# Weight tiles stored as a bf16 copy in DRAM at their first use and loaded from it afterwards

## The chip, the cores and the metric

The kernel runs on the 8 cores of one Trainium2 chip. Each core takes half of one of the four sequences (4096 tokens, with a halo of 128 before them) and computes them without any exchange with the others. The metric is the device time of the slowest core in microseconds, as the median of several executions.

## What is computed

One decoder layer on x of shape (4, 8192, 1024): two SwiGLU FFNs (width 2816) with a mixer and a cross-attention between them. Inputs and weights are float32.

```python
h = h + 0.5 * swiglu(rms_norm(h, g_ffn1), w_ffn1_in, w_ffn1_out)
u = rms_norm(h, g_mix)
q, k, v, gate_b, gate_c, xc = split(u @ w_mix_in)        # q, k with rotary positions
attn = sliding_window_attention(q, k, v, sinks)          # window 128, 8 heads of q, 2 of k and v
conv = gate_b * causal_depthwise_conv3(gate_c * xc)
h = h + concat(rms_norm(attn), rms_norm(conv)) @ w_mix_out
h = h + memory_cross_attention(rms_norm(h, g_xattn), rms_norm(mem, g_mem), w_xq, w_xkv, w_xo)
h = h + 0.5 * swiglu(rms_norm(h, g_ffn2), w_ffn2_in, w_ffn2_out)
return rms_norm(h, g_final)
```

## The kernel before

Every engine runs a program of its own, written by hand; they meet only at semaphores. The order comes from `plan()`. A slot is one FFN unit on TensorE: a chain of 8 matmuls of 128x512 for a gate or up projection ("g", "u"), or of 11 for a block of the output projection ("o"). `JOBS` (line 154) lists eight FFN jobs of 1024 tokens each: f1 on tokens 0, 1 and 2, f2 on 0, f1 on 3, f2 on 1, 2 and 3. Job 0 has 146 slots, each other one 120. A job runs its FFN width in two halves: eleven input chunks, then the output projection for n = 0 and n = 1. From job 1 on, the mixer and the cross-attention of the eight half-blocks of 512 tokens (H = 0 to 7) are laid between the FFN slots, 90 slots a half, by `plan_half` (line 295). So there are two streams: the FFN, and the mixer, whose input h1 is written by the f1 jobs and whose output h2 is read by the f2 jobs, both in DRAM.

Weights do not fit into SBUF. They lie in DRAM as f32, cut into tiles. A tile of [128, 2048] is 1 MB as f32 and 512 KB as bf16 in SBUF. FFN input tiles (22 for each FFN, key (j, "in", c)) serve the gate and the up projection of one chunk; output tiles (key (j, "out", fh, n, p), p = 0, 1, 2) come in threes, the third of 384 KB. The mixer has one kv, two q, four cx, four gb (256 KB), four mo tiles in each half, and four kq and four vo tiles. The last two kinds are products that the kernel computes at its start and stores as bf16 in DRAM. FFN tiles go into a ring of six places (`tF`), mixer tiles into a smaller one (`tM`). Each is loaded anew for each job or half: 176 + 96 FFN loads and 15 x 8 = 120 mixer loads of f32, and 64 of kq and vo.

POOL issues all weight loads (`load`, line 1536, its DMA is line 1542), and the DMA converts f32 to bf16 on its way. Before a load POOL waits until TensorE has read the tiles that lie under the new one (("tileread", k)). In the same queue POOL computes the roots of the norms (`root`, L1529 and L1533). SP issues everything else, in the order of the slots: `load_x` (L1617, rows of x or h2 into xst for the FFN norm, two at a time), `load_hF` (L1582, the residual), `store` (L1591, L1596), `load_hM` (L1624, the rows of h1 for the mixer's next half; waits at L1623 for the h2 stores of the half before, as they leave the same buffer), and the h2 stores (L1682). A norm is: rows loaded, squared and summed on ACT (L989), the root on POOL, scaled on DVE (xn, L1190), transposed on TensorE (L696), copied to uF or uM on ACT (L1002).

Of the kernel before, what the change touches and what calls it, by code (L numbers as in the profile page):

```python
# [7 lines left out]
BF16 = mybir.dt.bfloat16  # L8
# [7 lines left out]
KC = 8  # L16
DFF = 2816
FC = 22
FH = 11
# [134 lines left out]
JOBS = [("f1", 0), ("f1", 1), ("f1", 2), ("f2", 0), ("f1", 3), ("f2", 1), ("f2", 2), ("f2", 3)]  # L154
# [5 lines left out]
def job_units(j):  # L160
    out = []
    for fh in range(2):

        for group in [(0, 1, 2)] + [(c,) for c in range(3, FH)]:
            for s in range(2):
                for c in group:
                    out += [("g", j, fh * FH + c, s), ("u", j, fh * FH + c, s)]
            if j == 0:
                out += [("gh", j, fh * FH + c, -1) for c in group]
        for n in range(2):  # L170
            out += [("o", j, fh, n, b) for b in out_blocks(j)]
    return out


def out_blocks(j):
# [192 lines left out]
def build_program(cfg):  # L368
# [4 lines left out]
    NS = len(units)  # L373
# [26 lines left out]
    sin_d = nc.dram_tensor("sintab", [128, RT], F32, kind="Internal")  # L400
    kq_d = nc.dram_tensor("kq", [4 * 128, KC * 256], BF16, kind="Internal")
    vo_d = nc.dram_tensor("vo", [4 * 128, KC * 256], BF16, kind="Internal")
    cos_d = nc.dram_tensor("costab", [128, RT], F32, kind="Internal")


# [101 lines left out]
    def sig(name, step=1):  # L507
        return Sig(ev, es.enter_context(nc.semaphore(name)), step)
# [12 lines left out]
    s_csh = sig("cos_sin_halo_landed", 16)  # L521
    s_pos = sig("pos_landed", 16)
    s_tab = [sig(f"table_stored{i}", 16) for i in range(2)]
    s_prod = [sig(f"product_stored{i}", 16) for i in range(2)]
    pe_full = sig("pe_bank_full")
    act_gate = sig("act_tanh_done")
# [9 lines left out]
    pool_norm = sig("pool_norm_step")  # L536
    dve_soft = sig("dve_softmax_step")
    dve_out = sig("dve_bank_evicted")
    every = [*s_const, *s_tF, *s_tM, *s_xst, *s_hF, *s_hst, *s_hM, *s_h2, s_gF, s_gM, s_cs, s_csh, s_pos, *s_tab, *s_prod,
             pe_full, act_gate, act_norm, act_out, act_prob, act_tab, dve_const, dve_ffn, dve_norm, dve_rope,  # L540
             pool_norm, dve_conv, dve_soft, dve_out]

# [950 lines left out]
    def tile_src(key):  # L1493
        if key[0] in ("xk", "xv", "xqT", "xoR"):
            return {"xk": wxk_d, "xv": wxv_d, "xqT": wxq_d, "xoR": wxo_d}[key[0]].ap()[key[1] * 128:(key[1] + 1) * 128, :]
        if key[1] == "in":
            return win_d[JOBS[key[0]][0]].ap()[key[2] * 128:(key[2] + 1) * 128, :]
        if key[1] == "out":
            j, _, fh, n, p = key
            i = fh * 2 + n  # L1500
            return wout_d[JOBS[j][0]].ap()[i * 128:(i + 1) * 128, 2048 * p:min(2048 * p + 2048, 5632)]
        if key[1] == "kv":
            return wkv_d.ap()
        if key[1] == "mo":
            i = key[2] * 2 + key[3]
            return wmo_d.ap()[i * 128:(i + 1) * 128, :]
        d = {"q": wq_d, "cx": wcx_d, "gb": wgb_d, "kq": kq_d, "vo": vo_d}[key[1]]
        return d.ap()[key[2] * 128:(key[2] + 1) * 128, :]

    def tile_loads():  # L1510

# [12 lines left out]
    def pool_program(e, seen):  # L1524
        e.dma_start(out=cbf[:, :, :], in_=consts_d.ap()).then_inc(*s_const[0].tick(("consts",)))
        def root(key, f, n, nfeat, after, *names):
            for s in seen.need(*after, ("mhalf",)):
                e.wait_ge(*s)
            e.tensor_scalar(out=f[:, 1, 0:n], in0=f[:, 0, 0:n], scalar1=1.0 / nfeat, scalar2=RMS_EPS,  # L1529
                            op0=ALU.mult, op1=ALU.add).then_inc(*pool_norm.tick(("mean", key)))  # L1530
            for s in seen.need(("mean", key)):
                e.wait_ge(*s)
            e.tensor_tensor(out=f[:, 2, 0:n], in0=f[:, 1, 0:n], in1=mhalf[:, 0:n], op=ALU.pow).then_inc(  # L1533
                *pool_norm.tick(*names))

        def load(key, landed, under):
            for s in seen.need(*[("tileread", k) for k in under],
                               *([("prodst", 7), ("prodst", 6)] if key[1] == "kq" else []),
                               *([("prodst", 15), ("prodst", 14)] if key[1] == "vo" else [])):
                e.wait_ge(*s)  # L1540
            t = views[key]
            e.dma_start(out=t[:, :, :], in_=tile_src(key).rearrange("p (k n) -> p k n", n=t.shape[2])).then_inc(  # L1542
                *landed.tick(("tile", key)))

        loads = tile_loads()
        for k in range(NS):
            while loads and loads[0][0] < k:
                load(*loads.pop(0)[2:])
            for step in steps[k]:
                kind, a = step[0], step[1:]  # L1550
                if kind == "masks":
                    e.dma_start(out=maskb[:, :, :], in_=masks_d.ap()).then_inc(*s_const[3].tick(("masks",)))
                    e.dma_start(out=sinks[:, 0, :], in_=sinks_d.ap()).then_inc(*s_const[1].tick(("sinks_in",)))
                elif kind == "newton":
                    nk, = a
                    root(nk, sm[r_sm.of(nk)], n_width(nk), D, [("ss", nk, c) for c in range(n_width(nk))], ("root", nk))
                elif kind == "newtonM":
                    H, part = a
                    root(("M", H, part), mx[2 * (H % 2) + part], 4, 512,
                         [("ssc", H, 3)] if part else [("ssa", H, blk) for blk in range(4)], ("rootM", H, part))  # L1560
        for t in loads:
            load(*t[2:])


    def sp_program(e, seen):
# [76 lines left out]
        def load_tables(H):  # L1642
# [4 lines left out]
            for r in range(4):  # L1647
# [3 lines left out]
                if H == 0:  # L1651
                    e.dma_start(out=cosT[p, 0:128], in_=cos_d.ap()[0:32, 1024:1152]).then_inc(*s_csh.tick(("csh",)))
                    e.dma_start(out=sinT[p, 0:128], in_=sin_d.ap()[0:32, 1024:1152]).then_inc(*s_csh.tick(("csh",)))

        load_hF(0, 0)
        load_hF(0, 1)
        load_gF(("FN", 0))
# [2 lines left out]
        e.dma_start(out=gcol[:, :], in_=gcol_d.ap()).then_inc(*s_const[2].tick(("gcol",)))  # L1660
        load_gM(("mem",))
        for k in range(NS):
            for step in steps[k]:
                kind, a = step[0], step[1:]
                if kind == "xload":
                    load_x(*a)
                elif kind == "gF":
                    load_gF(*a)
                elif kind == "gM":
                    load_gM(*a)  # L1670
                elif kind == "hF":
                    load_hF(*a)
                elif kind == "store":
                    store(*a)
                elif kind == "hM":
                    load_hM(*a)
                elif kind == "h2":
                    H, b = a
                    for s in seen.need(*[("xo", H, q, b // 2) for q in range(4)]):
                        e.wait_ge(*s)  # L1680
                    r0 = H * 512 + b * 128
                    e.dma_start(out=h2_d.ap()[r0:r0 + 128, :], in_=hM[:, b, :]).then_inc(*s_h2[b].tick(("h2", H, b)))  # L1682
                elif kind == "pos":
                    i, = a
                    for s in seen.need(("posread", i - 1)):
                        e.wait_ge(*s)
                    e.dma_start(out=posi[:, :], in_=pos_d.ap()[:, i * RCH:(i + 1) * RCH]).then_inc(*s_pos.tick(("pos", i)))
                elif kind == "kqst":
                    h, hp = a
                    c = 2 * h + hp  # L1690
                    for s in seen.need(("staged", c)):
                        e.wait_ge(*s)
                    e.dma_start(out=kq_d.ap()[h * 128:(h + 1) * 128, hp * 1024:(hp + 1) * 1024], in_=stage[c % 2][:, :]).then_inc(
                        *s_prod[c % 2].tick(("prodst", c)))
                elif kind == "vost":
                    h, mb = a
                    c = 8 + 2 * h + mb
                    for s in seen.need(("staged", c)):
                        e.wait_ge(*s)
                    e.dma_start(out=vo_d.ap().rearrange("(q p) (k n) -> p q k n", q=4, k=KC)[:, :, 2 * h + mb, :],  # L1700
                                in_=stage[c % 2][:, :].rearrange("p (q n) -> p q n", q=4)).then_inc(
                        *s_prod[c % 2].tick(("prodst", c)))
                elif kind == "tstore":
                    i, w = a
                    for s in seen.need(("tab", i, w)):
                        e.wait_ge(*s)
                    d, t = (cos_d, tabC) if w else (sin_d, tabS)
                    e.dma_start(out=d.ap()[:, i * RCH:(i + 1) * RCH], in_=t[:, :]).then_inc(*s_tab[w].tick(("stored", "tab", i, w)))
                elif kind == "cs":
                    load_tables(*a)  # L1710
# [166 lines left out]
```

## Time and profile before

| | |
|---|---|
| median of 3 runs | 2817.64 us (2815.94 to 3003.24) |
| profiled execution | 2844.49 us |
| span of the cores in it | 2792.3 to 2842.9 us, the slowest is core 1 |
| TensorE (PE) busy, core 1 | 2693.0 us, 95% of the span |
| VectorE, ScalarE, GpSimd busy | 1552.0, 875.4, 363.5 us |
| HBM read and written, core 1 | 535.45 MB and 55.71 MB |

Busy times come from the page of the slowest core. PE is TensorE, PEld its weight loads, DVE VectorE, ACT ScalarE, POOL GpSimd, SP SyncE. "SPq" and "POOLq" are the queues of SP and POOL, where DMAs are issued. The granted clock is TensorE's, as a share of its full 2.4 GHz. The chain of waits follows the work that ended last back from the end, step by step to what released it. Sizes of DMAs are those at the destination.

### The profile page before, as it was taken

The numbers are of one execution on the slowest core, as the hardware profiler recorded it, in microseconds if no ns is written. First come the engines' busy times: TensorE is split into PE (matmuls) and PEld (weight loads), VectorE is DVE, ScalarE is ACT, GpSimd is POOL, SyncE is SP. The second block draws the span as 40 slices with busy tenths as digits, with TensorE's granted clock in tenths as the row PEclk, the third lists the DMA queues.
The fourth block names the chain that finished last, engine by engine and source line by source line (L and its number), as shares of the span: only waits on it lengthen the run. The fifth ranks groups of instructions, "written<-read, shape, count | busy, mean of one in ns | idle before, by whom it ended". The sixth has DMA issues, their size and how long they took to land.

```text
span 2842.9 us, 45496 instructions; the slowest of 8 cores (2792.3 to 2842.9 us)
## 1 busy us (share of the span) xinstructions
PE 2693.0 (95%) x15326; PEld 1373.0 (48%) x15326; DVE 1552.0 (55%) x2942; ACT 875.4 (31%) x1996; POOL 363.5 (13%) x677
## 2 busy tenths in 40 slices
PE   6999899999999999999979999999999989999997
PEld 3554344554455445544544455445544544465443
DVE  4543456546664675466537754665476546654434
ACT  3222323223332343223424322333133422343111
POOL 2100110111111111101111111111111110111000
PEclk9999888999999999999989999999999999999999
DMA  9766766574767556755567747576755694545753
GB/s 191 126 124 124 174 124 142 113 163 97 167 167 175 102 122 163 180 120 113 127 151 156 160 110 159 109 171 167 166 92 116 148 217 106 119 106 116 165 89 85
DMA packets 118386, 392.57 MB, mean 138 GB/s; under 512 B 13712, under 2 KB 19472, under 8 KB 118160
## 3 DMA queue, kind: packets, MB, share of 16 engines
q0 software_dynamic: 68288, 235.14, 46.4%
q1 hardware_dynamic: 49872, 154.50, 15.9%
q8 instruction: 130, 2.13, 0.3%
q14 instruction: 96, 0.79, 0.1%
HBM read 535.45 MB, written 55.71 MB: 208 GB/s over the span
## 4 chain that ended last, share of the span: by engine, by line
PE 82%; DMA 8%; DVE 4%; issue 3%; ACT 1%; POOL 0%; DVEq 0%; SPq 0%; ACTq 0%; POOLq 0%
PE ps L653 78%; DMA h<-hM 3%; DVE xn L1190 2%; DMA xst<-x 2%; PE ps L696 1%; DMA xst<-h 1%; DMA hM<-h 1%; DVE hF L1199 1%; PE ps L811 1%; DMA vo<-stage 1%; DMA hF<-x 1%; PE ps L848 1%; PE ps L837 1%; ACT junk L989 1%; PE ps L825 1%
## 5 line engine op out<-in xcount | busy, mean ns | idle before, releaser
L653 PE MATMUL ps<-uF,wt 128*128 128x512 bf16 x5632 | 1298.2, 384 | 4.3 <-DVE sg L1162 3.3
L653 PEld LDWEIGHTS ps<-uF,wt 128*128 128x128 bf16 x5632 | 551.4, 99 | 652.8 <-issue 67.1
L653 PE MATMUL ps<-wt,act 128*128 128x512 bf16 x2816 | 646.1, 386 | 0.5 <-DVE sg L1162 0.5
L968 ACT ACTIVATE sg<-ps 128x512 f32<-128x512 f32 (+1 forms) x374 | 216.4, 579 | 927.9 <-PE ps L653 837.1
L653 PEld LDWEIGHTS ps<-wt,act 128*128 128x128 bf16 x2816 | 277.4, 99 | 331.3 <-issue 31.5
L1162 DVE SCALAR_TENSOR_TENSOR sg<-sg,ps 128x512 f32<-128x512 f32 (+1 forms) x374 | 247.0, 660 | 269.3 <-ACT sg L968 268.0
L1177 DVE SCALAR_TENSOR_TENSOR hF<-ps,hF 128x512 f32<-128x512 f32 x256 | 176.8, 691 | 350.5 <-PE ps L653 331.9
L1170 DVE TENSOR_TENSOR act<-sg,ps 128x512 bf16<-128x512 f32 x352 | 242.0, 687 | 135.2 <-PE ps L653 117.2
L653 PE MATMUL ps<-uM,wt 128*128 128x512 bf16 x1088 | 263.7, 386 | 15.3 <-DVE mx L1468 11.7
L653 PE MATMUL ps<-wt,mixT 128*128 128x256 bf16 (+1 forms) x1536 | 244.2, 308 | 3.3 <-ACT uF L1002 2.6
L1542 POOL DMA_DIRECT2D wt<-w_ffn_in x176 | 95.3, 546 | 915.3 <-PE ps L653 649.3
L696 PE MATMUL ps<-cbf,xn 128*128 128x128 bf16 x1056 | 85.3, 233 | 105.6 <-DVE xn L1190 101.6
L653 PEld LDWEIGHTS ps<-wt,mixT 128*128 128x128 bf16 x1536 | 147.2, 98 | 79.1 <-issue 10.5
L653 PEld LDWEIGHTS ps<-uM,wt 128*128 128x128 bf16 x1088 | 102.6, 99 | 146.2 <-issue 45.3
L653 PE MATMUL ps<-wt,uM 128*128 128x256 bf16 (+1 forms) x1280 | 138.2, 262 | 0.0
L696 PEld LDWEIGHTS ps<-cbf,xn 128*128 128x128 bf16 x1056 | 70.1, 104 | 133.8 <-issue 126.6
L1381 DVE SCALAR_TENSOR_TENSOR hM<-ps,mx,hM 128x512 f32<-128x512 f32 x128 | 94.0, 749 | 62.5 <-PE ps L653 40.8
L1542 POOL DMA_DIRECT2D wt<-w_ffn_out x96 | 52.2, 544 | 587.9 <-PE ps L653 409.8
L653 PEld LDWEIGHTS ps<-wt,uM 128*128 128x128 bf16 x1280 | 114.4, 98 | 21.4 <-issue 0.2
L989 ACT ACTIVATE junk<-hM 128x1024 bf16<-128x1024 f32 x64 | 67.5, 1055 | 147.4 <-DMA hM<-h 91.5
L1002 ACT COPY uF<-ps 128x1024 bf16<-128x1024 bf16 x60 | 59.5, 1013 | 156.7 <-PE ps L696 156.3
L1289 DVE TENSOR_REDUCE soft<-ps 128x2 f32<-128x512 f32 x64 | 44.3, 692 | 113.5 <-PE ps L653 113.5
(167 smaller groups left out, 2047.0 us busy)
## 6 DMA issues: line engine op xcount, KB each, us to landing
wt<-w_ffn_in POOLq DMA_DIRECT2D x176, 512.0 KB, 7.5
wt<-w_ffn_out POOLq DMA_DIRECT2D x64, 512.0 KB, 6.3
hF<-x SPq DMA_DIRECT2D x32, 512.0 KB, 7.0
h<-hF SPq DMA_DIRECT2D x32, 512.0 KB, 7.7
wt<-w_cx POOLq DMA_DIRECT2D x32, 512.0 KB, 7.9
hM<-h SPq DMA_DIRECT2D x32, 512.0 KB, 9.8
wt<-w_mo POOLq DMA_DIRECT2D x32, 512.0 KB, 7.8
wt<-kq POOLq DMA_DIRECT2D x32, 512.0 KB, 5.3
```

The costliest lines, as they stand in the source:

```text
L653: m = e.matmul(out, lhsT=a, rhs=b, start=i == 0, stop=i == len(pairs) - 1)
L696: m = e.transpose(psb(b)[:, kc * 128:(kc + 1) * 128], t[:, kc * 128:(kc + 1) * 128], identb)
L968: e.activation(out=t[:, 0:n], in_=ps[:, B.of(unit), 0:n], func=AF.Tanh, scale=0.5).then_inc(*act_gate.tick(("sg", unit)))
L989: e.activation(out=junk[:, :], in_=src, func=AF.Square, accum_out=t[:, 0, i:i + 1]).then_inc(*act_norm.tick(("ss", nk, i), ("junk", junk_n ...
L1002: e.copy(out=dst, in_=psb(B.of(key)).rearrange("p (k c) -> p k c", k=KC)).then_inc(*act_out.tick(("free", key), *names))
L1162: e.scalar_tensor_tensor(out=t[:, 0:n], in0=t[:, 0:n], scalar=1.0, in1=ps[:, B.of(gate), 0:n], op0=ALU.add, op1=ALU.mult).then_inc(*dve_ff ...
L1170: e.tensor_tensor(out=dst, in0=t[:, 0:n], in1=up, op=ALU.mult).then_inc(*dve_ffn.tick(("free", unit), ("sgread", gate), ("act", j, c, s)))
L1177: e.scalar_tensor_tensor(out=dst, in0=ps[:, B.of(unit), :], scalar=0.25, in1=dst, op0=ALU.mult, op1=ALU.add).then_inc(*dve_ffn.tick(("free ...
L1190: e.scalar_tensor_tensor(out=t[:, :], in0=src, scalar=sm[r_sm.of(nk)][:, 2, i:i + 1], in1=g[:, :], op0=ALU.mult, op1=ALU.mult).then_inc(*d ...
L1289: e.tensor_reduce(out=t[:, 0, 0:2], in_=ps[:, B.of(key), :].rearrange("p (h n) -> p h n", h=2), axis=AX.X, op=ALU.max, negate=True).then_i ...
L1381: e.scalar_tensor_tensor(out=hb, in0=ps[:, B.of(key), :], scalar=mx[2 * (H % 2) + part][:, 2, blk:blk + 1], in1=hb, op0=ALU.mult, op1=ALU. ...
L1542: e.dma_start(out=t[:, :, :], in_=tile_src(key).rearrange("p (k n) -> p k n", n=t.shape[2])).then_inc(*landed.tick(("tile", key)))
```

## The change

Nine DRAM tensors of bf16 are added (`kept_d`), one for each kind of weight. `kept_at(key)` names for each tile the load whose tile is stored: f1's input tiles of the first half (c below 11) in job 1, its other input tiles and its output tiles in job 0, all of f2's in job 3, the mixer's in half 0. kq and vo are not stored, as they are in DRAM as bf16 already. The stores are issued by SP. Before the steps of a slot SP takes the tiles whose first use on TensorE lies in that slot, waits for each until it has landed, and issues a DMA from its place in the ring to the copy. There are 44 + 24 + 15 = 83. A later load of the same weights reads the copy, after a wait for its store, and is still issued by POOL. Before POOL overwrites a tile that is stored, it waits for the store too, beside TensorE's reads.

```diff
+def kept_at(key):
+    if key[0] in ("xk", "xv", "xqT", "xoR") or key[1] in ("kq", "vo"):
+        return None
+    if key[1] in ("in", "out"):
+        st = JOBS[key[0]][0]
+        j = 3 if st == "f2" else 1 if key[1] == "in" and key[2] < FH else 0
+        return (j, *key[1:])
+    return (0, *key[1:])
...
+    kept_d = {("f1", "in"): nc.dram_tensor("k1_in", [FC * 128, KC * 256], BF16, kind="Internal"),
...
+              "mo": nc.dram_tensor("k_mo", [4 * 128, 4 * 512], BF16, kind="Internal")}
...
+    s_kept = [[sig(f"{n}_tile_kept{i}", 16) for i in range(8)] for n in ("ffn", "mix")]
...
     def tile_src(key):
...
+        return placed(key, kept(key) is not None and kept(key) != key)
+
+    def kept(key):
+        first = kept_at(key)
+        return first if first is not None and key[0] >= first[0] else None
+
+    def placed(key, copy):
         if key[1] == "in":
+            st = JOBS[key[0]][0]
+            return (kept_d[st, "in"] if copy else win_d[st]).ap()[key[2] * 128:(key[2] + 1) * 128, :]
...
+    def is_kept(key):
+        return kept_at(key) == key
...
         def load(key, landed, under):
-            for s in seen.need(*[("tileread", k) for k in under],
+            for s in seen.need(*[("tileread", k) for k in under], *[("kept", k) for k in under if is_kept(k)],
+                               ("kept", kept(key)) if kept(key) is not None and kept(key) != key else None,
...
+        keeps = [[] for _ in range(NS)]
+        for n, ring in enumerate((tF, tM)):
+            for key, _, _ in ring.order:
+                if is_kept(key):
+                    keeps[ring.of[key]["from"]].append((key, s_kept[n][ring.of[key]["i"] % 8]))
+
+        def keep(key, stored):
+            t = views[key]
+            for s in seen.need(("tile", key)):
+                e.wait_ge(*s)
+            e.dma_start(out=placed(key, True).rearrange("p (k n) -> p k n", n=t.shape[2]), in_=t[:, :, :]).then_inc(
+                *stored.tick(("kept", key)))
...
         for k in range(NS):
+            for pair in keeps[k]:
+                keep(*pair)
             for step in steps[k]:
```

## Rows read from the trace of the kernel before

**Rows 1.** Spans and clocks of the cores: us, mean granted clock.

```profile
core 1: 2842.9 us, clock 0.974
core 2: 2814.1 us, clock 0.986
...
core 7: 2792.3 us, clock 0.990
```

**Rows 2.** The page's groups, core 1: count, busy us, mean ns, idle before.

```profile
L653 PE MATMUL ps<-uF,wt 128*128 128x512 bf16 x5632 | 1298.2, 384 | 4.3 <-DVE sg L1162 3.3
```

**Rows 3.** TensorE's waits: us in total, times, longest; first core 2, then core 7.

```profile
PE ps L696 <- DVE xn L1190: 98.4, 55, 14.6
...
PE ps L696 <- DVE xn L1190: 83.4, 54, 15.1
```

**Rows 4.** Timeline of TensorE, core 2: start, duration, instruction, idle before it.

```profile
616.42 1.01 PE L696 MATMUL ps<-cbf,xn 128*128 128x128 bf16 x8 [3.10 <-DVE xn L1190]
...
709.53 1.01 PE L696 MATMUL ps<-cbf,xn 128*128 128x128 bf16 x8 [4.73 <-DVE xn L1190]
...
1074.51 1.01 PE L696 MATMUL ps<-cbf,xn 128*128 128x128 bf16 x8 [4.17 <-DVE xn L1190]
...
1175.12 0.61 PE L696 MATMUL ps<-cbf,xn 128*128 128x128 bf16 x8 [3.69 <-DVE xn L1190]
...
1458.21 1.01 PE L696 MATMUL ps<-cbf,xn 128*128 128x128 bf16 x8 [14.35 <-DVE xn L1190]
...
1736.62 1.01 PE L696 MATMUL ps<-cbf,xn 128*128 128x128 bf16 x8 [3.93 <-DVE xn L1190]
...
1831.73 1.01 PE L696 MATMUL ps<-cbf,xn 128*128 128x128 bf16 x8 [5.28 <-DVE xn L1190]
...
2296.35 1.01 PE L696 MATMUL ps<-cbf,xn 128*128 128x128 bf16 x8 [8.64 <-DVE xn L1190]
```

**Rows 5.** Chain of waits, core 2, 1415 to 1458: start, us, what.

```profile
1415.00 12.48 DMA h<-hM
...
1440.84 11.75 DMA xst<-x
```

**Rows 6.** DMA queues, core 2 (packets, MB, share) in 591:616, 690:709, 1055:1074, 1149:1175, 1415:1458, 2266:2296.

```profile
q0 software_dynamic: 552, 2.00, 50.4%
q1 hardware_dynamic: 1084, 3.92, 42.4%
...
q0 software_dynamic: 674, 2.24, 72.5%
...
q0 software_dynamic: 469, 1.72, 55.0%
...
q0 software_dynamic: 577, 2.09, 47.4%
...
q0 software_dynamic: 864, 3.15, 43.9%
...
q0 software_dynamic: 559, 2.01, 38.9%
```

**Rows 7.** Windows, core 2: length, PE, PEld, DVE, ACT, POOL busy, PEclk, DMA share, GB/s.

```profile
604.00:634.00 30.00, 25.41 (x157) 13.37 (x157) 13.77 (x20) 11.41 (x19) 3.93 (x8) 0.94 0.67 151
...
1446.00:1476.00 30.00, 16.98 (x103) 9.19 (x106) 11.61 (x15) 13.36 (x19) 5.85 (x10) 0.77 0.43 111
```

**Rows 8.** DMA queues, core 2, whole span: packets, MB, share of 16 engines.

```profile
q0 software_dynamic: 68288, 235.14, 46.5%
q1 hardware_dynamic: 49872, 154.50, 15.9%
```

**Rows 9.** DMA issues, core 2, whole span: count, KB each, median us to landing.

```profile
h<-hF SPq DMA_DIRECT2D x32, 512.0 KB, 7.2
wt<-w_cx POOLq DMA_DIRECT2D x32, 512.0 KB, 8.0
...
wt<-kq POOLq DMA_DIRECT2D x32, 512.0 KB, 5.2
```

More of the change, by code:

```diff
@@ L402, in build_program @@
     vo_d = nc.dram_tensor("vo", [4 * 128, KC * 256], BF16, kind="Internal")
+    kept_d = {("f1", "in"): nc.dram_tensor("k1_in", [FC * 128, KC * 256], BF16, kind="Internal"),
+              ("f2", "in"): nc.dram_tensor("k2_in", [FC * 128, KC * 256], BF16, kind="Internal"),
+              ("f1", "out"): nc.dram_tensor("k1_out", [4 * 128, FH * 512], BF16, kind="Internal"),
+              ("f2", "out"): nc.dram_tensor("k2_out", [4 * 128, FH * 512], BF16, kind="Internal"),
+              "kv": nc.dram_tensor("k_kv", [128, KC * 256], BF16, kind="Internal"),
+              "q": nc.dram_tensor("k_q", [2 * 128, KC * 256], BF16, kind="Internal"),
+              "cx": nc.dram_tensor("k_cx", [4 * 128, KC * 256], BF16, kind="Internal"),
+              "gb": nc.dram_tensor("k_gb", [4 * 128, KC * 128], BF16, kind="Internal"),
+              "mo": nc.dram_tensor("k_mo", [4 * 128, 4 * 512], BF16, kind="Internal")}
     cos_d = nc.dram_tensor("costab", [128, RT], F32, kind="Internal")
@@ L538, in build_program @@
     dve_out = sig("dve_bank_evicted")
-    every = [*s_const, *s_tF, *s_tM, *s_xst, *s_hF, *s_hst, *s_hM, *s_h2, s_gF, s_gM, s_cs, s_csh, s_pos, *s_tab, *s_prod,
+    every = [*s_const, *s_tF, *s_tM, *s_xst, *s_hF, *s_hst, *s_hM, *s_h2, s_gF, s_gM, s_cs, s_csh, s_pos, *s_tab, *s_kept[0], *s_kept[1], *s_prod,
              pe_full, act_gate, act_norm, act_out, act_prob, act_tab, dve_const, dve_ffn, dve_norm, dve_rope,
@@ L1495, in tile_src @@
             return {"xk": wxk_d, "xv": wxv_d, "xqT": wxq_d, "xoR": wxo_d}[key[0]].ap()[key[1] * 128:(key[1] + 1) * 128, :]
+        if key[1] in ("kq", "vo"):
+            return {"kq": kq_d, "vo": vo_d}[key[1]].ap()[key[2] * 128:(key[2] + 1) * 128, :]
+        return placed(key, kept(key) is not None and kept(key) != key)
[3 more added lines that the diff above has]
+    def placed(key, copy):
         if key[1] == "in":
-            return win_d[JOBS[key[0]][0]].ap()[key[2] * 128:(key[2] + 1) * 128, :]
+            st = JOBS[key[0]][0]
+            return (kept_d[st, "in"] if copy else win_d[st]).ap()[key[2] * 128:(key[2] + 1) * 128, :]
         if key[1] == "out":
             j, _, fh, n, p = key
[L1500 to L1508, printed above, removed]
+            st, i = JOBS[j][0], fh * 2 + n
+            return (kept_d[st, "out"] if copy else wout_d[st]).ap()[i * 128:(i + 1) * 128, 2048 * p:min(2048 * p + 2048, 5632)]
+        d = kept_d[key[1]] if copy else {"kv": wkv_d, "q": wq_d, "cx": wcx_d, "gb": wgb_d, "mo": wmo_d}[key[1]]
+        i = 0 if key[1] == "kv" else key[2] * 2 + key[3] if key[1] == "mo" else key[2]
+        return d.ap()[i * 128:(i + 1) * 128, :]
+    def is_kept(key):
+        return kept_at(key) == key
     def tile_loads():
```

## Prediction

> **What bounds the kernel now.** I began with the spans and clocks of the cores. Core 1, the one on the profile page, took 2842.9 us, but its mean granted clock is 0.974, while core 2 needed 2814.1 us at 0.986 and core 7 2792.3 us at 0.990 [rows 1]. The profiled execution (2844.49 us, its slowest core's span plus 1.6 us around it) is therefore a bad base. The median of the runs, 2817.64 us, is 3.5 us above core 2's span, so I work out the sum on core 2 and carry the difference over to the median.
>
> The page's groups come next. The 5632 FFN input matmuls of 128x512 are busy 1298.2 us, 0.23 us apiece [rows 2]. With TensorE busy 95% of the span (the table above), at most a few per cent can come from anything that is not a matmul, and the change touches no matmul.
>
> Then the waits. In TensorE's list no line waits for a weight tile. Its one large entry is the transposes (L696) that wait for the normalised rows xn: 98.4 us on core 2 and 83.4 us on core 7 [rows 3]. The timeline of TensorE shows where this happens. Apart from the start-up there are eight stalls of 3 us or more between 616 and 2296 us, and they add up to 3.10 + 4.73 + 4.17 + 3.69 + 14.35 + 3.93 + 5.28 + 8.64 = 47.9 us [rows 4].
>
> The chain says what each waits for. Ahead of the longest stall stand a store of hM to h2 (12.48 us from 1415.00), a second such store, and only from 1440.84 on the load of x into xst (11.75 us) [rows 5]. SP is an in-order queue: load_hM waits for the h2 store to land, and load_x stands behind it. A norm follows, and then TensorE. So the weights matter only by the DMA time that they take from these transfers. That time is large: in the first of the stalls' stretches the two big queues have 50.4 + 42.4 = 93% of the 16 engines, and in all of them POOL's queue q0, which carries little but weights, has 39 to 73% [rows 6]. Weights are thus not waited for, and still lengthen what is.
>
> A stall has an echo in the clock. In the 30 us around the first of the eight, a stall of 3.10 us, the granted clock is 0.94, and around the longest it is 0.77 [rows 7]. The losses are 0.06 x 30 = 1.8 us and 0.23 x 30 = 6.9 us, near half of the stall each time (0.58 and 0.48). In these stretches the clock fell from 2.4 to 1.2 GHz after TensorE had stood still, and came back when it was at work.
>
> **What a tile costs.** Over the run q0 took 46.5% of 16 engines and q1 15.9% [rows 8], on 2814 us 1309 and 447 us. q1 copies without a change of type: 447 / 154.5 MB = 2.9 us per MB. Of q0's 235.14 MB (counted at the bf16 destination) the 64 kq and vo tiles are 33.6 MB of bf16 read as bf16. At 2.9 us per MB that is 97 us. The other 201.6 MB are read as f32, twice the bytes, and cost (1309 - 97) / 201.6 = 6.0 us per MB, which is 3.0 per MB read. So the engines' time goes by the bytes of the wider side, and a copied tile should cost half. Landing times say the same less sharply: kq 5.2 us against w_cx 8.0 us [rows 9].
>
> **The change, part by part.**
> *Loads made cheaper.* FFN input tiles: f1 reads the copy in 22 + 33 loads, f2 in 66, together 121 of 176. FFN output tiles: 72 of 96. Mixer tiles: 15 x 7 = 105 of 120. That is 298 loads with 145.7 MB at the destination, each MB cheaper by 3.0 us: 437 us of engine time saved.
> *Stores added.* 44 input tiles, 24 output pieces and 15 mixer tiles, 83 in all, 41.4 MB x 2.9 = 120 us. The DMA share falls from 62.4% by (437 - 120) / 2814 = 11 points, to about 51%. The stores are issued in three stretches only: f1 in jobs 0 and 1, the mixer in half 0, f2 in job 3.
> *What the saving is worth.* Only the stalls count. In a stretch where the engines are full, halving q0's part takes half of its share times the length off the transfers. One by one, with the shares of [rows 6]:
> - 616: 0.504 / 2 x 25 = 6.3 us, more than 3.10: gone. The one at 1736 stands in the same place of the plan three jobs later, with copied tiles too: gone.
> - 709: 0.725 / 2 x 19 = 6.9 us against 4.73: gone. The one at 1831 is its like: gone.
> - 1074: the kq and vo tiles are half of q0's bytes there and stay, and the next job's f2 tiles are a first use. I take 2 us off, 2.2 left.
> - 1175, in job 3: two w_ffn_out and one w_ffn_in loads stay f32, only cx and gb are copies. A third of q0 halves: 0.474 / 6 x 26 = 2.1 us off. Two or three stores of 1.5 us are put into this stretch: +4. Left: 5.6.
> - 1458, the end of job 3, whose loads ahead (three w_ffn_in of job 4, q, cx) are all copies: 0.439 / 2 x 43 = 9.4 us off, some 2 us back for the output tiles' stores. Left: 7.
> - 2296: 0.389 / 2 x 30 = 5.8 of 8.64. Left: 2.8.
> Left in all 17.6, so 30.3 us less waiting, and half as much again from the clock, 15 us: 45 us. I check this rate on two cores of the same run. Core 7 waits 15.0 us less than core 2, and its clock of 0.990 against 0.986 is worth 0.004 x 2814 = 11 us. Together that is 26 us, where the spans differ by 21.8: a factor of 0.83. So 45 x 0.83 = 37 us gained.
> *What the stores cost.* On SP the 83 issues and the wait for a tile that lands before its first use delay little by themselves. Queued behind a waiting store stand load_x, load_hM, load_hF and the h2 stores. Each store sits in the slot of the tile's first use on TensorE, and its tile lands several slots ahead, so SP passes it no later than TensorE does. On POOL the new wait is for the store of the tile below, in front of the next load. Behind it stand the roots of the norms, and ACT, DVE and TensorE wait for those. An input tile is read for 32 matmuls x 0.23 = 7.4 us from its first use, and a store such as h<-hF lands in 7.2 us (median) [rows 9], so the two waits end together. A store late by a whole h2 landing holds the load by some 12 us. The cover is the ring of six tiles, five reads of 7.4 us less a landing of 7.5 us, about 30 us. If that were gone, each late tile would show as TensorE waiting for wt.
> No row shows such a store of weights, so both ends: 0 if all are covered, 120 us if each holds up the path for its whole engine time. I take 6 us, near the lower end, since the nearest row, h<-hF, is a store of the same 512 KB on the same queue, and nothing in the trace waits for wt while those run. Of these, 4 us are the three output tiles stored among the last x loads of job 0 (1.34 MB x 2.9), where the stalls are short but uncovered, and 2 us are for roots that come late.
> The Trainium skill speaks against the stores (DMA: Bandwidth & Descriptors, "Anatomy of one DMA"): a transfer's fixed cost is mostly the wait for the write receipt, and HBM is the slowest target; its fit gives an estimate of about 3.2 us for 512 KB to land. The rows here show 7.2 us under load, so the page changes nothing in the sum.
>
> Sum: 37 gained, 6 paid, 31 us less, 2817.6 - 31 = 2786.6. I say 2786 us.
>
> **Rivals.**
> 1. *All eight stalls go*, since a lighter queue speeds up every leg of the chain: 47.9 + 24 for the clock = 72, x 0.83 = 60 us, and the stores are free: 2758 us, just past the 2%. For it: the stretches are full, and core 7 already lives with less. Against: two of the stretches hold first uses, and hM, h and x keep their own bytes. 12%.
> 2. *The transfers stay as long as they are*, being set by SP's order and their own bytes (q1 has 42.4% in the first stretch). Gain 0 to 10 us, stores 6: 2814 to 2824 us. 13%.
> 3. *The copies are no cheaper to read*, the change not doing what it says, if the destination's bytes set the time: 2817.6 plus 6 to 12 us, 2824 to 2830. The kq row speaks against it. 5%.
> 4. *Slower:* POOL's wait for the store before it overwrites a tile puts SP's queue and POOL's in step. A store held behind a load_hM that waits for a landing holds a load, the load holds the roots behind it, and the norm that should feed the x loads is late. If the whole engine time of the stores shows, it is 120 us against 37 gained: 2817.6 + 83 = 2901 us. It decides for slower by over 2% from 56 + 37 = 93 us of the 120. For it: two in-order queues now wait on each other in three jobs. Against: the cover of 30 us. 10%.
>
> **The numbers.** The likeliest has 60%, its own range 2765 to 2805 (the gain taken by a half or by a half more). The 2% that a measurement of this kernel can tell from no change is 56 us, so faster begins below 2761. Faster takes rival 1, 12%; slower takes rival 4, 10%; the rest, 78%, is within 2%. The range of 8 in 10 goes from rival 1's 2758 to 2825, the upper end of rival 2.
>
> **What would show it.** The share of q0 should fall to about 31% and q1's rise to about 20%. HBM reads should fall by 146 MB and writes rise by 41 MB. Copied w_cx and w_ffn_in tiles should land in some 5 us. TensorE's wait for xn should fall from 98 to near 65 us on core 2, with the stalls of jobs 1, 4 and 6 gone and that in job 3 (1175) no shorter. The mean clock should rise by 0.005. I am wrong if TensorE waits for wt, if POOL's L1542 waits for stores, or if the spans of jobs 0, 1 and 3 grow by more than 6 us together.

## The result, and the profile after

The changed kernel takes 0.9867 of the time of before (95% interval 0.9844 to 0.9889): 2779 us in its undisturbed executions (2778.57, 2779.13 and 2780.59) against 2817.47. The other two executions, in which one die ran at a clearly lower granted clock, are left out of every ratio here. The forecast was 2786 us, most likely within 2%. By the ratio 38 us were gained, where 31 had been worked out.

In the changed file the lines have moved: L653 is L674, L696 L717, L1190 L1211, L1542 L1574, L1529 L1560. Spans and clocks of the cores (us, mean granted clock), against [rows 1]:

```profile
core 0: 2761.0 us, clock 0.994
core 1: 2775.0 us, clock 0.991
core 2: 2766.0 us, clock 0.993
core 3: 2779.0 us, clock 0.991
core 4: 2772.6 us, clock 0.992
core 5: 2759.6 us, clock 0.994
core 6: 2775.3 us, clock 0.990
core 7: 2758.4 us, clock 0.994
```

The slowest core is now core 3, so it stands here for what core 2 was before. Its queues (packets, MB, share of 16 engines), against [rows 8], and the page's HBM line:

```profile
q0 software_dynamic: 64960, 235.14, 33.1%
q1 hardware_dynamic: 61824, 195.93, 20.5%
...
HBM read 389.69 MB, written 97.12 MB: 175 GB/s over the span
```

q0 fell from 46.5 to 33.1% (31 had been worked out), q1 rose from 15.9 to 20.5% (20). HBM reads fell by 145.8 MB and writes rose by 41.4 MB. So the stores cost what the step on a tile's price said, and the copied loads a little more. Landing times on core 3 (count, KB each, median us), against [rows 9]:

```profile
wt<-k_in POOLq DMA_DIRECT2D x121, 512.0 KB, 4.8
wt<-w_ffn_in POOLq DMA_DIRECT2D x55, 512.0 KB, 10.6
...
k_in<-wt SPq DMA_DIRECT2D x44, 512.0 KB, 10.4
h<-hF SPq DMA_DIRECT2D x32, 512.0 KB, 6.0
...
wt<-k_cx POOLq DMA_DIRECT2D x28, 512.0 KB, 5.0
```

A copied tile lands in 5 us. A store of one takes 10.4 us, not the 7.2 us of the neighbouring h<-hF before. TensorE's wait for xn on core 3 (total us, times, longest), against [rows 3], and then all its stalls from 300 us on of more than 3 us, against [rows 4]:

```profile
PE ps L717 <- DVE xn L1211: 72.1, 46, 14.0
```

```profile
303.36 0.61 PE L717 MATMUL ps<-cbf,xn 128*128 128x128 bf16 x8 [3.34 <-DVE xn L1211]
332.47 1.01 PE L717 MATMUL ps<-cbf,xn 128*128 128x128 bf16 x8 [4.07 <-DVE xn L1211]
1070.48 1.01 PE L717 MATMUL ps<-cbf,xn 128*128 128x128 bf16 x8 [4.34 <-DVE xn L1211]
1167.85 1.01 PE L717 MATMUL ps<-cbf,xn 128*128 128x128 bf16 x8 [6.27 <-DVE xn L1211]
1446.96 1.01 PE L717 MATMUL ps<-cbf,xn 128*128 128x128 bf16 x8 [7.80 <-DVE xn L1211]
```

Of the eight stalls three are left, 4.34 + 6.27 + 7.80 = 18.4 us (17.6 had been worked out, of 47.9). They stand at the ends of job 2 and job 3 and inside job 3. Two at the end of job 0 (303 and 332 us) are longer than any that core 2 had there before, where none reached 2 us. The stall at 1167 us is not the old one of 1175 us come early. A half's norm there goes in two pairs of blocks. In the kernel before, core 2, TensorE stood 0.61 us for the first pair:

```profile
1166.18 0.61 PE L696 MATMUL ps<-cbf,xn 128*128 128x128 bf16 x8 [0.61 <-DVE xn L1190]
```

and 3.69 us for the second, at 1175.12 [rows 4]. Now it stands 6.27 us for the first, and comes to the second without a wait:

```profile
1174.36 1.06 PE L717 MATMUL ps<-cbf,xn 128*128 128x128 bf16 x16
```

All eight cores show the same: the wait for the second pair (1.49 to 5.26 us before) is gone, and a new one of 2.99 to 6.54 us stands at the first. The chain ahead of it, core 3 (start, us, what):

```profile
1145.56 5.41 DMA h<-hM
...
1151.48 12.63 DMA k_in<-wt
```

The row loads are not what is late. ACT had the squares of the first pair ready at 1159.43:

```profile
1159.24 0.19 ACT L1010 ACTIVATION_READ_ACCUMULATOR junk<-hM 128x1 f32 x1
```

and POOL's timeline (start, duration, instruction, idle before it) shows who waits:

```profile
1164.64 0.53 POOL L1574 DMA_DIRECT2D wt<-w_ffn_out  x1 [15.22 <-DMA k_in<-wt]
1165.24 0.19 POOL L1560 TENSOR_SCALAR sm<-sm 128x2 f32<-128x2 f32 x1
```

POOL stands 15.22 us before a load, since the tile below is still being stored. SP could issue that store only at 1151.48, behind the h2 stores and the wait of load_hM. The root of the norm that TensorE waits for comes right behind the load, 5.8 us after its squares were ready. In the whole run POOL waited 46.7 us for stores on this core, in six waits. TensorE waited for no weight tile.

### The profile page after: what moved, and what is told of

Same layout as the page of the kernel before. It is cut to its first block, busy times and chain, and to the rows that moved or that the text cites. A ratio compares the mean times of both kernels' runs of the same rounds, so it can differ in the third digit from the quotient of the medians.

```text
span 2779.0 us, 45745 instructions; the slowest of 8 cores (2758.4 to 2779.0 us)
## 1 busy us (share of the span) xinstructions
PE 2656.7 (96%) x15326; PEld 1362.5 (49%) x15326; DVE 1551.4 (56%) x2942; ACT 875.7 (32%) x1996; POOL 364.5 (13%) x677
## 3 DMA queue, kind: packets, MB, share of 16 engines
q0 software_dynamic: 64960, 235.14, 33.1%
q1 hardware_dynamic: 61824, 195.93, 20.5%
## 4 chain that ended last, share of the span: by engine, by line
PE 86%; DMA 5%; DVE 4%; issue 3%; ACT 1%; POOL 0%; DVEq 0%; SPq 0%; ACTq 0%; POOLq 0%
PE ps L674 81%; DVE xn L1211 2%; PE ps L717 2%; DMA h<-hM 1%; DMA xst<-x 1%; DVE hF L1220 1%; PE ps L832 1%; DMA vo<-stage 1%; PE ps L869 1%; ACT junk L1010 1%; DMA hF<-x 1%; DMA xst<-h 1%; PE ps L858 1%; PE ps L846 1%; DMA k_in<-wt 0%
## 5 line engine op out<-in xcount | busy, mean ns | idle before, releaser
L674 PE MATMUL ps<-uF,wt 128*128 128x512 bf16 x5632 | 1281.8, 380 | 4.9 <-DVE sg L1183 3.9
L674 PEld LDWEIGHTS ps<-uF,wt 128*128 128x128 bf16 x5632 | 547.1, 98 | 641.1 <-issue 21.0
L674 PE MATMUL ps<-wt,act 128*128 128x512 bf16 x2816 | 638.2, 382 | 0.5 <-DVE sg L1183 0.5
L674 PEld LDWEIGHTS ps<-wt,act 128*128 128x128 bf16 x2816 | 275.4, 99 | 326.0 <-issue 12.7
L674 PE MATMUL ps<-uM,wt 128*128 128x512 bf16 x1088 | 257.3, 379 | 16.5 <-DVE mx L1489 12.8
L674 PE MATMUL ps<-wt,mixT 128*128 128x256 bf16 (+1 forms) x1536 | 244.2, 308 | 3.4 <-ACT uF L1023 2.7
L674 PEld LDWEIGHTS ps<-wt,mixT 128*128 128x128 bf16 x1536 | 147.2, 98 | 79.1 <-issue 10.6
L674 PEld LDWEIGHTS ps<-uM,wt 128*128 128x128 bf16 x1088 | 101.3, 98 | 143.4 <-issue 30.5
L717 PE MATMUL ps<-cbf,xn 128*128 128x128 bf16 x1056 | 81.8, 228 | 76.1 <-DVE xn L1211 72.1
L1574 POOL DMA_DIRECT2D wt<-k_in x121 | 65.2, 541 | 625.8 <-PE ps L674 410.8
L674 PE MATMUL ps<-wt,uM 128*128 128x256 bf16 (+1 forms) x1280 | 137.8, 262 | 0.0
L674 PEld LDWEIGHTS ps<-wt,uM 128*128 128x128 bf16 x1280 | 114.1, 98 | 21.4
L717 PEld LDWEIGHTS ps<-cbf,xn 128*128 128x128 bf16 x1056 | 68.0, 102 | 102.0 <-issue 93.9
L1010 ACT ACTIVATE junk<-hM 128x1024 bf16<-128x1024 f32 x64 | 67.5, 1055 | 119.7 <-DMA hM<-h 63.9
L1072 ACT ACTIVATE pfour<-ps,soft 128x128 f32<-128x128 f32 x256 | 90.8, 371 | 44.0 <-DVE soft L1330 44.0
## 6 DMA issues: line engine op xcount, KB each, us to landing
k_in<-wt SPq DMA_DIRECT2D x44, 512.0 KB, 10.4
```

The costliest lines, as they stand in the source:

```text
L674: m = e.matmul(out, lhsT=a, rhs=b, start=i == 0, stop=i == len(pairs) - 1)
L717: m = e.transpose(psb(b)[:, kc * 128:(kc + 1) * 128], t[:, kc * 128:(kc + 1) * 128], identb)
L1010: e.activation(out=junk[:, :], in_=src, func=AF.Square, accum_out=t[:, 0, i:i + 1]).then_inc(*act_norm.tick(("ss", nk, i), ("junk", junk_n ...
L1072: m = e.activation(out=pf4[f][:, n, :], in_=ps[:, B.of(key), h2 * 256 + 128:h2 * 256 + 256], func=AF.Exp, bias=soft[i][:, 0, n:n + 1], acc ...
```

## The experiments

Theory: the gain is made by shorter transfers in the stretches of the eight stalls, and the stores cost a few us. Rivals: the gain comes from the lighter traffic as a whole; or the stores, through the new waits of SP and POOL, cost much and the cheaper loads hide it.

**The stores alone.** The change with every load left at f32:

```diff
     def tile_src(key):
-        return placed(key, kept(key) is not None and kept(key) != key)
+        return placed(key, False)
```

> All 83 stores and both waits for them stay, but every load reads the f32 weights. Theory (the gain is shorter transfers in the stretches of the eight stalls, the stores cost little): the stores add 120 us of engine time over jobs 0, 1 and 3, of which 6 to 15 us reach the end: 2823 to 2833 us, 1.002 to 1.006 of before. TensorE never waits for wt. Rival (the stores put SP's and POOL's queues in step and cost much, which the cheaper loads hide): 2870 us or more.

Measured: 1.0043 (1.0027 to 1.0059), 12 us slower than before, within the 6 to 15 forecast. The stalls at 1180 and 1467 us of core 3, its slowest:

```profile
1180.51 1.01 PE L717 MATMUL ps<-cbf,xn 128*128 128x128 bf16 x8 [10.14 <-DVE xn L1211]
1467.65 1.01 PE L717 MATMUL ps<-cbf,xn 128*128 128x128 bf16 x8 [13.01 <-DVE xn L1211]
```

The first is again at the first pair of the norm, behind a wait of POOL's for a store (19.09 us). The two pairs together cost TensorE 4.3 us on core 2 before. On all eight cores this stall is 7.9 to 10.1 us long, so some 5 of the 12 us are seen in this one place of job 3, where f2 is stored, before the echo in the clock; the stall at the end of job 3 did not grow. The rival of dear stores falls for this amount of them. Since stores alone cost 12 us and the whole change gains 38, the cheaper loads are worth about 50 on top of the stores.

**The loads alone.** All 298 cheaper loads, but only 13 stores:

```diff
+    def rep(key):
+        st = JOBS[key[0]][0] if key[1] in ("in", "out") else ""
+        if key[1] == "in":
+            return (0, "in", 11) if st == "f1" else (3, "in", 0)
+        if key[1] == "out":
+            return (0 if st == "f1" else 3, "out", 0, 0, key[4])
+        return (0, *[key[1], 0, 0][:len(key) - 1])
...
     def is_kept(key):
-        return kept_at(key) == key
+        return kept_at(key) == key and rep(key) == key
```

> The loads of the change, all 298 from a bf16 copy, but only 13 tiles are stored, one of each kind, and all copies of a kind are read from that one place (so most weights are replaced by others). Theory: 70 stores fewer give back the 6 us that they cost, 2773 us, 0.984 of before. Rival (the stores cost much): 2750 us or less. Rival (the stores are free): as the changed kernel, 0.987.

Measured: 0.9841 (0.9823 to 0.9859), or 2773 us. Set beside 0.9867, the 70 stores cost 0.26% or 7 us, where the prediction had 6; the two intervals overlap, so this is the likeliest value and not a sharp one. The stalls near 1160 us are below 1.5 us on all eight cores here, those of both pairs, while those near 1063 us (four cores) and 1425 us (all) stay. So the cheaper loads take the old stall inside job 3 away whole, and the one that the changed kernel has there is the stores' own. That all copies of a kind are read from one place here was not tried by itself.

**The copies only around the stalls, and everywhere but there.** Two complements. Both keep all 83 stores:

```diff
+STRETCHES = [(74, 89), (104, 119), (224, 239), (254, 269), (342, 359), (434, 449), (464, 479), (614, 629)]
...
-        return placed(key, kept(key) is not None and kept(key) != key)
+        return placed(key, kept(key) is not None and kept(key) != key and near_stall(key))
+    issued = {}
+    def near_stall(key):
+        k = issued[key] - base[1]
+        return any(a <= k < b for a, b in STRETCHES)
```

(`issued` holds the slot at which POOL takes the load up, counted from the start of job 1; the other kernel has "and not near_stall".) 54 of the 298 loads fall inside, 244 outside.

> As the changed kernel with all its stores, but only the loads that POOL issues in 122 slots around the eight stalls read the copy (well under a third of the 298), all other loads read f32. Theory (stalls alone): most of the gain stays, at least 25 of 37 us, 2780 to 2792 us. Rival (the gain comes from the lighter traffic as a whole): the gain goes by the number of loads, 2805 us or more.

> The complement of the run before: copies are read everywhere but in the 122 slots around the eight stalls. Theory (stalls alone): hardly anything is gained, and the stores are paid, 2812 to 2825 us, though three quarters of the loads are cheaper. Rival (lighter traffic as a whole): 2790 us or less.

Measured, both on the chip of the stores alone: inside 0.9893 (0.9878 to 0.9909), 2783 us. Outside there is a single execution to compare, 2821.94 us, so no interval can be given. On the same chip the kernel before took 2813.5 us and the stores alone 2824.6 us (medians). The queues of core 2 in the two, inside first:

```profile
q0 software_dynamic: 67520, 235.14, 45.0%
```

```profile
q0 software_dynamic: 65728, 235.14, 34.7%
```

The kernel with 54 cheap loads leaves q0 near its old 46.5%, and still has 30 of the 38 us. The one with 244 cheap loads takes q0 down to 34.7%, almost as far as the whole change, and is not faster than before. Set against the stores alone, the 54 loads gain 42 us and the 244 some 3. The stalls of the latter are those of the stores alone. Three of core 2 (start, duration, instruction, idle before it):

```profile
1166.08 1.01 PE L718 MATMUL ps<-cbf,xn 128*128 128x128 bf16 x8 [7.25 <-DVE xn L1212]
1455.73 1.01 PE L718 MATMUL ps<-cbf,xn 128*128 128x128 bf16 x8 [15.91 <-DVE xn L1212]
...
2284.10 1.01 PE L718 MATMUL ps<-cbf,xn 128*128 128x128 bf16 x8 [5.31 <-DVE xn L1212]
```

The rival of lighter traffic as a whole is out, as far as one execution tells: the gap between the two kernels is 39 us, where the executions of the kernel before that enter its median on that chip lie within 6 us.

**Each tile stored twice.**

```diff
-            e.dma_start(out=placed(key, True).rearrange("p (k n) -> p k n", n=t.shape[2]), in_=t[:, :, :]).then_inc(
-                *stored.tick(("kept", key)))
+            for copy in (1, 2):
+                e.dma_start(out=placed(key, copy).rearrange("p (k n) -> p k n", n=t.shape[2]), in_=t[:, :, :]).then_inc(
+                    *stored.tick(("kept", key)))
```

> Each of the 83 tiles is stored twice, one DMA behind the other, the second into DRAM that nobody reads; POOL waits for both. 117 us more of engine time in jobs 0, 1 and 3. Theory (only what falls on the stalls of job 3 and on the x loads at the end of job 0 reaches the end; storing alone cost 12 us): 10 to 20 us more than the changed kernel, 2789 to 2800 us, 0.990 to 0.994 of before. Rival (the stores put SP and POOL in step): 2840 us or more, with POOL waiting long at the loads.

Measured: 1.0025 (1.0006 to 1.0043), 2824 us. That is 45 us above the changed kernel for some 120 us of engine time more (41.4 MB at the prediction's 2.9 us per MB): a miss, by more than double of what I expected, though short of the rival's figure too. The first 83 stores cost 7 us and the second 83 cost 45. TensorE's waits on core 2:

```profile
PE ps L859 <- DVE hM L1403: 16.0, 1, 16.0
...
PE ps L675 <- DMA wt<-k_out: 11.0, 1, 11.0
```

Now TensorE waits for a weight tile, which it does in no other run. The two waits are 27 us that the changed kernel does not have, and all eight cores show both. The chain of core 2, 470 to 530 us, tells how (start, us, what; L1702 is the store's issue on SP):

```profile
462.62 10.44 SPq L1702
473.10 2.94 SPq L1702
...
484.38 5.36 SPq L1618
...
498.05 18.44 DMA k_gb_b<-wt
517.69 0.54 POOL wt L1578
...
518.65 1.04 POOL mx L1568
519.79 0.76 DVE hM L1403
520.88 0.59 PE ps L859 x4
```

SP is kept busy by issuing alone, 10.44 us for one store; the store, issued late, takes 18.44 us; POOL waits for it; the root behind POOL's load (L1568) is late, then DVE, then TensorE. This is the queue of waiters of the prediction's fourth rival, in job 1, where the mixer's and f1's stores fall together. Two links differ: what holds the store is SP's own slow issuing and not a load_hM, and the late root belongs to the mixer's output (hM) and not to the norm that feeds the x loads. As a mechanism the rival was not wrong. To be as dear as it said, it needs more stores than the change has.

**Few stores.** A version built on what the runs inside and outside showed: only the 25 tiles are stored that the loads near the stalls need.

```diff
+CHOSEN = {"f1": [("in", 0), ("in", 1), ("in", 2), ("in", 20), ("in", 21),
+                 ("out", 1, 0, 0), ("out", 1, 0, 1), ("out", 1, 1, 2)],
+          "f2": [("in", 0), ("in", 1), ("in", 2), ("in", 9), ("in", 10), ("out", 0, 0, 0), ("out", 0, 0, 1)],
+          "mix": [("kv",), ("q", 0), ("q", 1), ("cx", 0), ("cx", 3), ("gb", 0), ("gb", 2), ("gb", 3),
+                  ("mo", 1, 0), ("mo", 1, 1)]}
...
 def kept_at(key):
-    if key[0] in ("xk", "xv", "xqT", "xoR") or key[1] in ("kq", "vo"):
+    if key[0] in ("xk", "xv", "xqT", "xoR") or key[1] in ("kq", "vo") or key[1:] not in CHOSEN[stream(key)]:
         return None
```

> Only the 25 tiles are stored that the loads around the eight stalls need, and all later loads of these 25 read the copy; the other 58 tiles are always read as f32. None of the output tiles at the ends of jobs 0 and 3, and none of the input tiles in the stall at 1156 us, is stored there. Theory: the whole gain of the change without most of its cost, 2768 to 2778 us, 0.982 to 0.986. Rival (lighter traffic as a whole still counts): 2785 us or more.

Measured: 0.9823 (0.9805 to 0.9842), 2768 us, with a q0 share of 41.5% on core 2. It beats the changed kernel with under a third of its stores, as expected. On its slowest core (5) two stalls of over 3 us are left behind job 0's end:

```profile
1066.16 0.61 PE L728 MATMUL ps<-cbf,xn 128*128 128x128 bf16 x8 [3.40 <-DVE xn L1222]
1432.53 1.01 PE L728 MATMUL ps<-cbf,xn 128*128 128x128 bf16 x8 [5.30 <-DVE xn L1222]
```

**The order at the end of job 3.** The last load of x goes ahead of the second load of hM:

```diff
-                    put(f - 3, "xload", ("FN", j + 1, q), 0)
-                    put(f - 3, "xload", ("FN", j + 1, q), 1)
+                    x = f - 4 if (j, q) == (3, 3) else f - 3
+                    put(x, "xload", ("FN", j + 1, q), 0)
+                    put(x, "xload", ("FN", j + 1, q), 1)
...
-        put(1 if H == 0 else -14 + 2 * (b // 2), "hM", H, b)
+        put(1 if H == 0 else -11 if H == 4 and b > 1 else -14 + 2 * (b // 2), "hM", H, b)
```

> The changed kernel, with one step of SP moved at the end of job 3: the last load of x is issued ahead of the second load of hM, so it no longer waits for the h2 store to land. Theory (that stall is the serial chain in SP's queue): the stall of 6.3 to 7.8 us shrinks by about 4 us and its echo in the clock by 2: 2773 to 2777 us. Rival (the stall is set by the transfers' sum and not by their order): no change, 2779 us.

Measured: 0.9852 (0.9834 to 0.987), 2776 us. The stall on core 2, 6.31 us in the changed kernel:

```profile
1433.11 0.61 PE L718 MATMUL ps<-cbf,xn 128*128 128x128 bf16 x8 [3.12 <-DVE xn L1212]
```

It shrank by 3.2 us (over the eight cores from 6.0 to 7.8 us down to 3.1 to 4.7), and the x load is alone in the chain, no h2 store ahead of it. So the serial order of SP's queue had a part in this stall. The 4 us between the two ratios lie within overlapping intervals.

> Both: 25 stores and SP's step moved. Theory: the two gains add, 2763 to 2773 us, 0.980 to 0.984 of before. Rival (they share one gain, since with few stores the x load is fast already): as the better of the two alone.

Measured, with both: 0.982 (0.9801 to 0.9838), 2767 us, the fastest kernel of this study, but not apart from few stores alone (0.9823). Neither theory on whether the gains add is decided by a difference of 1 us.

**Three stores moved out of job 3.**

```diff
-        j = 3 if st == "f2" else 1 if key[1] == "in" and key[2] < FH else 0
+        j = 5 if st == "f2" and key[1] == "in" and key[2] in (3, 4, 5) else 3 if st == "f2" else 1 if key[1] == "in" and key[2] < FH else 0
```

> The changed kernel, but three of f2's input tiles (chunks 3, 4 and 5), whose stores SP can only issue behind the h2 store and the hM load near 1150 us, are stored at their next use in job 5. In job 3 POOL then waits for none of them. Theory (the stall near 1160 us is POOL waiting 15 us for such a store, with the norm's root behind it): that stall (4.4 us on core 2, 6.3 on core 3) shrinks to 1 us or less, with its echo 4 to 8 us, 2772 to 2776 us, 0.984 to 0.985 of before, though three loads more are f32 and the number of stores is the same. Rival (it is the first-use f32 tiles and the bytes there): the stall stays at 3 us or more and the time at 2778 to 2780 us.

Measured: 0.9856 (0.9838 to 0.9873), 2777 us, 1 us past the edge of what was expected and 3 us below the changed kernel, with overlapping intervals: the time alone does not tell the two apart. The stall itself is gone on all eight cores (between 1100 and 1400 us the longest is 2.4 us, on core 2, at the second pair), though the same number of tiles is stored and the loads there are as before. POOL's timeline of core 2:

```profile
1156.13 0.53 POOL L1574 DMA_DIRECT2D wt<-w_ffn_out  x1 [5.86 <-PE ps L674]
1160.49 0.19 POOL L1560 TENSOR_SCALAR sm<-sm 128x2 f32<-128x2 f32 x1 [3.84 <-ACT junk L1010]
```

POOL waits for TensorE again, and the root waits for its squares alone. The run takes the bytes of three stores out of this place together with the wait, so by itself it does not part the two. The trace of the changed kernel does: there the squares were ready and the root stood behind POOL's wait. What held this norm was the wait for a store.

## Why the prediction was right, and where its steps were not

- *What bounds the kernel.* Held. Weights are not waited for and still lengthen what is: the run with 54 copied loads has four fifths of the gain, the run with 244 has none.
- *A tile's price by the bytes of its wider side.* Held: shares of 33.1 and 20.5% against 31 and 20. The saving on q0 was smaller than worked out (0.465 x 2814 - 0.331 x 2779 = 389 us against 437): a copied MB cost not quite half.
- *The stalls one by one.* Held in sum, 18.4 us left against 17.6, and in part by luck. 1074 kept 4.34 us (2.2 forecast), 1458 kept 7.80 (7), and 2296 went altogether (2.8). The old stall at 1175 went too, where 1.6 us of it was to stay, and 6.27 us of a new one came, where +4 was put down for the stores: that the two make the forecast 5.6 or so is chance. TensorE's whole wait for xn fell to 72.1 us on core 3 and to 62.7 us on core 2, the faster of that pair of cores now; near 65 had been forecast. What working on one core hid: before, stalls of 3 us or more stood near 709 us on cores 1, 2, 4 and 6 alone, and near 1831 us on 1, 2 and 4 alone.
- *The clock's echo.* The mean clock rose by 0.005 from core 2 before to core 3 after, as forecast, worth 14 us. With the 47.9 - 18.4 = 29.5 us of stalls that makes 43.5, and 39 after some 4.6 us more at the end of job 0 (3.34 + 4.07 against 1.4 each). The span fell by 35.1 us. The factor on these terms is thus 0.9, though this sets core 3 beside another core, core 2. The 0.83, also taken from two cores, was too low, and it is a part of the 7 us by which the gain was forecast too small.
- *The price of the stores.* 6 us was forecast, 7 measured. The reasoning behind it had a step that failed. It said that a store lands in 7.2 us and so ends with TensorE's 7.4 us of reading, and that a late store is covered by the ring of six tiles. The store took 10.4 us (median), and the cover is one for the weights alone. The root of the norm that stands behind POOL's load has no such cover. At 1167 us POOL waited 15.22 us for a store and TensorE 6.27 us for the root. I had named this queue of waiters and then counted 2 us for it and put the stall's length down to the stores' bytes. One of the three signs of being wrong that I had set down, POOL's load waiting for stores, thus came (46.7 us on core 3); TensorE waiting for wt did not, and the growth of jobs 0, 1 and 3 was not measured by itself. The sum came out right because both accounts of that stall give much the same number.
- *The term at the end of job 0.* 4 us for output tiles stored among the x loads: on core 3 stalls of 3.34 and 4.07 us stand there. Cores 0, 1 and 4 had one of 3.1 to 4.6 us near 300 us before, too. One of 3 us or more near 332 us stands on cores 3 and 6 of the changed kernel and on no core before or with 13 stores, so that one is likely the stores'. How much of the term is theirs was not measured by itself.
- *The Trainium skill's receipt rule* (DMA: Bandwidth & Descriptors, "Anatomy of one DMA") changed nothing in the sum. Its fit, made for transfers issued from GpSimd, would have 512 KB land in about 3.2 us, an estimate. The stores here are issued from SP: the shortest on core 2, of 384 or 512 KB, took 3.2 us, and the median of all of them 9.7 us. So under this load the trace has stores three times as long, and the measurement decides.
- *The rivals.* All eight stalls going (2758 us) did not happen; few stores, with one or two stalls left behind job 0, took 2768 us. Transfers of unchanged length are refuted by the 54 loads that gain 30 us, and copies no cheaper by q0's share and landing times of 5 us. The slower rival is a real mechanism. With the stores of the change it already makes the stall at 1167 us, and with twice as many it takes the whole gain.

## What to carry to other kernels

A transfer that nobody waits for was worth making cheaper here only where it shares the DMA engines with one that somebody waits for. So find the stalls, list what is in flight in them, and change those transfers first. 54 loads of 298 had four fifths of the gain here, and 25 stores did better than 83. When a buffer gets one more reader, price the wait by what stands behind it in the in-order queue that waits (here the norms' roots on POOL), and not by the slack of the buffer.

## What the runs showed of the hardware that was not expected

The issue of a DMA on SP had no fixed length. Stores of the changed kernel on core 2, by tile (min/median/max ns, first and last start in us):

```profile
L1697 SPq DMA_DIRECT2D k_in<-wt x44: 319/396/3932, 172.7 to 1338.7; - x44
...
L1697 SPq DMA_DIRECT2D k_gb<-wt x4: 390/1744/4292, 368.1 to 463.2; - x4
```

and with each stored twice:

```profile
L1702 SPq DMA_DIRECT2D k_cx<-wt x4: 1035/5670/13202, 394.6 to 482.7; - x4
```

An instruction that takes 0.32 us at the least took 13.2 us at 394.6 us, where the 16 DMA engines were busy all the time (share 1.01 from 395 to 410 us), and everything behind it in SP's program was late. Such issues stand in the chain ahead of TensorE's 16.0 us wait, when the cost of stores grew from 7 us for the first 83 to 45 us for the next. I take SP's full queue as the reason from the place and the time where it happens; no run isolates it.

Also, in each pair of neighbouring cores (0 and 1, 2 and 3, and so on) one is slower by 13 to 17 us in the spans above. Before, core 2 [rows 1] stood 14.7 us above core 3. The slower one has stalls that the other lacks (here those near 303, 332 and 1070 us on core 3, none of them over 3 us on core 2), and which of the two it is changes from run to run. The time of the kernel is that of the slower ones. Why one of a pair falls back was not tried.
